# A decoder step's early tiles: the gates' sends stand in the first attention, the copy of old rows in the delta stage, half of tile 0's output projection between the heads

**Profile.** One profiled execution on the slowest core, in us unless ns is written; L12 is line 12 of the kernel. 1 busy time (PEld: TensorE's weight loads), 2 busy tenths in 40 slices (PEclk: granted clock), 3 DMA queues, 4 the chain that ended last, 5 costly groups with the idle time before them and its releaser, 6 DMA issues. The chain is left out here.

```text
span 2247.2 us, 19282 instructions
## 1 busy us (share of the span) xinstructions
PE 1601.4 (71%) x5404; PEld 837.9 (37%) x5404; DVE 1466.8 (65%) x3504; ACT 493.6 (22%) x1351; POOL 829.6 (37%) x733
## 2 busy tenths in 40 slices
PE   5999679667437687676677775767666666668767
PEld 3548569654213332243232342323323333322311
DVE  3224444342588769878689887699577676773854
ACT  1222332111115222242112440112111120211211
POOL 0001125120044444344334443334765647542442
PEclk9999779665769898888888997898778788887989
DMA  4201200024388999899999899999899999998997
GB/s 184 76 4 38 72 1 1 5 89 177 104 367 347 380 418 414 325 379 412 390 419 408 343 420 397 363 419 407 314 402 419 379 418 384 414 387 339 386 420 315
DMA packets 111985, 670.53 MB, mean 298 GB/s; under 512 B 13196, under 2 KB 18604, under 8 KB 42056
## 3 DMA queue, kind: packets, MB, share of 16 engines
q0 software_dynamic: 83456, 587.24, 64.8%
q1 hardware_dynamic: 28424, 82.07, 9.9%
HBM read 662.18 MB, written 10.59 MB: 299 GB/s over the span
## 5 line engine op out<-in xcount | busy, mean ns | idle before, releaser
L1711 POOL DMA_INDIRECT ex_uv<-in_peer_uv_dram,ex_pick x544 | 672.4, 1236 | 940.6 <-PE ex_out L1801 439.0
L1801 PE MATMUL ex_out<-ex_uv,ex_diag 128*128 128x512 f32 (+1 forms) x1404 | 773.1, 695 | 327.5 <-ACT ex_diag L1783 295.4
L1726 DVE CUSTOM_DVE_ANT_0 ex_uv<-ex_uv,ex_xn 128x1024 f32<-128x1024 f32 x544 | 657.3, 1220 | 171.2 <-DMA ex_uv<-in_peer_uv_dram,ex_pick 160.9
L1801 PEld LDWEIGHTS ex_out<-ex_uv,ex_diag 128*128 128x128 f32 (+1 forms) x1404 | 276.2, 210 | 761.0 <-ACT ex_diag L1783 469.2
L1745 DVE SCALAR_TENSOR_TENSOR ex_hres<-ex_uv,ex_w,ex_hres 128x1024 f32<-128x1024 f32 x193 | 246.4, 1277 | 0.0
L1771 ACT ACTIVATE ex_ge<-ex_dots 128x2 f32<-128x2 f32 x272 | 55.3, 203 | 821.4 <-DVE ex_dots L1726 821.2
L1783 ACT ACTIVATE ex_diag<-sc_ident,ex_w 128x128 f32<-128x128 f32 x319 | 124.5, 391 | 199.4 <-DVE ex_w L1736 199.2
L1926 PE MATMUL r_pq<-ex_ring,r_xnT 128*128 128x512 f32 (+1 forms) x160 | 84.9, 676 | 23.2 <-DMA ex_ring<-in_peer_wq_dram 12.6
L1164 POOL DMA_INDIRECT sa_region<-in_cache_rows_dram,sa_page_row x64 | 68.6, 1072 | 21.4 <-issue 19.2
L1926 PE MATMUL r_acc<-ex_ring,mx_mixA 128*128 128x512 f32 (+1 forms) x80 | 43.3, 686 | 44.4 <-DMA ex_ring<-in_w_o_dram 44.3
L398 PE MATMUL pj_acc<-sw_w_rest,sh_mixX 128*128 128x512 f32 (+3 forms) x160 | 64.5, 546 | 0.0
(11 more groups left out here) (452 smaller groups left out, 2120.2 us busy)
## 6 DMA issues: line engine op xcount, KB each, us to landing
ex_ring<-in_w_o_dram SPq DMA_DIRECT2D x40, 512.0 KB, 13.0
ex_ring<-in_peer_wq_dram SPq DMA_DIRECT2D x40, 512.0 KB, 7.7
ex_uv<-in_peer_uv_dram,ex_pick POOLq DMA_INDIRECT x544, 11.3
pj_w_conv<-in_w_in_dram SPq DMA_DIRECT2D x3, 2048.0 KB, 7.9
sw_w_rest<-in_w_in_dram SPq DMA_DIRECT2D x5, 912.0 KB, 16.9
as_win<-in_win_rows_dram SPq DMA_DIRECT2D x8, 512.0 KB, 8.0
out_dram<-in_state_win_kv_dram SPq DMA_DIRECT2D x1, 4064.0 KB
sg_cs<-in_w_in_dram SPq DMA_DIRECT2D x3, 912.0 KB, 9.8
```

The costliest lines, as they stand in the source:

```text
L1711: pool.indirect_dma_start(self.uv[:, j % SLOTS, :], None, self.I["peer_uv"], bass.IndirectOffsetOnAxis(self.pick[:, m % 2, k:k + 1], 0))\
L1726: dve.tensor_tensor_reduce(u, u, self.xn[:, m % 2, :], 1.0, 0.0, ALU.mult, ALU.add, self.dots[:, n // BATCH % 2, at:at + 1])\
L1801: mm = pe.matmul(self.out[0:r, half, :], self.diag[:, i % D_SLOTS, 0:r], self.uv[:, s, c:c + 512], start=(j == ours[0]), stop=(j == ours[-1]))
```

**Timings so far.**

- time, median of 3 runs: 2246.5 us
- time of the profiled execution: 2248.9 us
- its span: 2247.2 us
- mean granted TensorE clock: 0.844
- PE busy: 1601.4 us (71%)
- DVE busy: 1466.8 us (65%)
- POOL busy: 829.6 us (37%)
- ACT busy: 493.6 us (22%)
- keys_stage: from 490.85 us
- first attention: from 514.6 us
- first route stage: from 547.8 us

**Computes.**

```python
xn = rmsnorm(x, norm1)
h = xn @ w_in                                   # one input projection for both groups of heads
...
o, s_new = gated_delta_chunked(q, k, v, gdec, beta, s0)          # group A, 4 heads of 128
o_g = (rmsnorm(o, gdn_norm) * silu(z)).reshape(B, L, 512)
gates = sigmoid(h[..., OFF_NG:].reshape(B, L, G, P, 3))
o_n = gates[..., 0:1] * o_cmp + gates[..., 1:2] * o_slc + gates[..., 2:3] * o_win   # group B, 8 heads of 64
new_win = concat([win_buf, win_new])[:, -wb:]   # most of it is a copy of old rows
hres = x + concat([o_g, o_n], axis=-1) @ w_o    # ONE output projection, 1024 x 1024
y = hres + peer(rmsnorm(hres, norm2), peer_wq, peer_subkeys, peer_u, peer_v)
# peer: for every token 8 heads x 16 of 16384 experts; rows u and v of each are gathered
```

**Change tried.** Three things move. The copy of the sample's old window rows (4064 KB, DRAM to DRAM) is issued at the start of the delta stage instead of at the end of keys_stage. The 4 sends that store the sample's gates to DRAM, and the 16 that bring them back in another order, leave keys_stage; SP issues them in the first attention, behind that stage's own transfers. Behind them it fills the ring with the second four chunks of the output projection, since the first four are now used there: after every second head of tile 0's attention, TensorE adds one of the four chunks that belong to the delta heads (mixG) into the experts' accumulator `ex.out`. The route stage of tile 0 then does the other four chunks (mixA) into the same accumulator, and VectorE adds the residual from it.

```diff
@@ delta stage, SP
             sp.dma_start(dtb[:, :], I["gdn_dt_bias"].to_broadcast([P, GH])).then_inc(small_in, 16)
+            sp.dma_start(O["win_sample"][0, :, 0:WIN - DEC_SEQ], I["state_win_kv"][0, :, DEC_SEQ:WIN])\
+                .then_inc(stored, 16)
             sp.dma_start(s0[:, :, :, :], I["state_gdn"][0].rearrange("b h k v -> k b h v")).then_inc(s0_in, 16)
...
-            sp.wait_ge(stored, 16 * (2 * TILES + DEC_BATCH + 1))
+            sp.wait_ge(stored, 16 * (2 * TILES + DEC_BATCH + 2))
@@ keys_stage, SP
             sp.dma_start(S.bias_w[:, :], I["bias_w"]).then_inc(S.bias_in, 16)
-            sp.wait_ge(gate_ok, 1)
-            for t in range(DEC_SEQ):
-                sp.dma_start(scratch["gates"][t], S.gates[t:NSAMP:DEC_SEQ, TILES - 1, :]).then_inc(gate_out, 16)
-            sp.wait_ge(gate_out, 16 * DEC_SEQ)
-            for t in range(DEC_SEQ):
-                for bb in range(DEC_BATCH // SEQS):
-                    sp.dma_start(S.gates_s[t:32 * SEQS:DEC_SEQ, bb, :],
-                                 dram(scratch["gates"], (t * DEC_BATCH + SEQS * bb) * 24, [[3, SEQS * NH], [1, 3]]))\
-                        .then_inc(S.gates_in, 16)
-            sp.dma_start(O["win_sample"][0, :, 0:WIN - DEC_SEQ], I["state_win_kv"][0, :, DEC_SEQ:WIN])\
-                .then_inc(S.rows_out, 16)
@@ attend_prompt_stage, m == 0, SP
                 ex.weights(sp, W_SLOTS)
                 sp.dma_start(ex.keys[:, :, :].rearrange("p h n -> p (h n)"), I["peer_keysT"]).then_inc(ex.keys_in, 16)
+                for t in range(DEC_SEQ):
+                    sp.dma_start(ex.gates_dram[t], S.gates[t:NSAMP:DEC_SEQ, TILES - 1, :]).then_inc(gate_out, 16)
+                sp.wait_ge(gate_out, 16 * DEC_SEQ)
+                for t in range(DEC_SEQ):
+                    for bb in range(DEC_BATCH // SEQS):
+                        sp.dma_start(S.gates_s[t:32 * SEQS:DEC_SEQ, bb, :],
+                                     bass.AP(ex.gates_dram.tensor, (t * DEC_BATCH + SEQS * bb) * 24, [[3, SEQS * NH], [1, 3]]))\
+                            .then_inc(S.gates_in, 16)
+                ex.weights(sp, 2 * W_SLOTS)
                 sp.wait_ge(table_in, 16)
@@ attend_prompt_stage, PE
                 if 1 <= i <= NH:
                     turn(i - 1)
+                if m == 0 and i % 2 == 0 and 2 <= i <= 2 * GH:
+                    ex.project_first(pe, i // 2 - 1)
                 ex.pe(pe, at(i + 0.8))
@@ Experts
+    def project_first(self, pe, k):
+
+        pe.wait_ge(self.ring_in[k % W_SLOTS], 16)
+        for part in range(2):
+            mm = pe.matmul(self.out[:, part, :], self.S.mixG[:, k, 0:P], self.ring[:, k % W_SLOTS, part * 512:part * 512 + 512],
+                           start=(k == 0), stop=False)
+        mm.then_inc(self.ring_used, 1)
@@ route_stage
+        mixed = [ex.out[:, i, :] for i in range(2)] if m == 0 else acc
...
-                for k in range(KD):
+                for k in range(GH if m == 0 and first == 0 else 0, KD):
...
-            project(acc, lambda k: S.mixG[:, k, m * P:m * P + r] if k < GH else S.mixA[:, k - GH, 0:r], 0, 0, 0.15)
+            project(mixed, lambda k: S.mixG[:, k, m * P:m * P + r] if k < GH else S.mixA[:, k - GH, 0:r], 0, 0, 0.15)
...
-                last = dve.tensor_tensor(hres[:, c], acc[part][0:r, :], hres[:, c], ALU.add)
+                last = dve.tensor_tensor(hres[:, c], mixed[part][0:r, :], hres[:, c], ALU.add)
```

More of the change, by code:

```diff
@@ L1047, in bias_tables, with keys_stage @@
     return dict(bias_p=bias_p, bias_s=bias_s, bias_w=laid(h, d, d <= WIN))
-def keys_stage(nc, I, O, S, scratch):
+def keys_stage(nc, I, O, S):
     with ExitStack() as ctx:
@@ L1059, in keys_stage @@
         gex_ok = a.sem("gex_ok")
-        qT_mm, kT_mm, qT_ok, kT_ok, cmp_mm, qbd_ok, gz_ok, gate_ok, gate_out = (a.sem(n) for n in (
-            "qT_mm", "kT_mm", "qT_ok", "kT_ok", "cmp_mm", "qbd_ok", "gz_ok", "gate_ok", "gate_out"))
+        qT_mm, kT_mm, qT_ok, kT_ok, cmp_mm, qbd_ok, gz_ok, gate_ok = (a.sem(n) for n in (
+            "qT_mm", "kT_mm", "qT_ok", "kT_ok", "cmp_mm", "qbd_ok", "gz_ok", "gate_ok"))
         chain = a.sem("chain")
         block = ctx.enter_context(nc.Block())
-        def dram(t, offset, dims):
-            return bass.AP(t.tensor, offset, dims)
         @block.sync
@@ L1194, in attend_prompt_stage @@
             row, rowf = a.sb("row", [P, 1], I32), a.sb("rowf", [P, 1])
-            table_in, row_ok = a.sem("table_in"), a.sem("row_ok")
+            table_in, row_ok, gate_out = a.sem("table_in"), a.sem("row_ok"), a.sem("gate_out")
         block = ctx.enter_context(nc.Block(no_gpsimd_drain=True))
@@ L2115, in _ @@
                 ex.stored(sp, m)
-            sp.wait_ge(ex.S.rows_out, 16)
         @block.gpsimd
@@ L2199, in shared_attend @@
     S.region = region
-    S.bias_in, S.gates_in, S.rows_out = a.sem("bias_in"), a.sem("gates_in"), a.sem("rows_out")
+    S.bias_in, S.gates_in = a.sem("bias_in"), a.sem("gates_in")
     S.kT_new, S.v_new = a.sb("kT_new", [P, 2, NSAMP]), a.sb("v_new", [NSAMP, 2, P])
@@ L2249, in decoder_step @@
             shared_attend(nc, whole, S)
-            keys_stage(nc, I, O, S, scratch)
+            keys_stage(nc, I, O, S)
         ex = Experts(nc, whole, I, O, S)
+        ex.gates_dram = scratch["gates"]
         n0 = 0
```

**Effect.** Faster: a run takes 0.72% less time than it did.

The changed kernel takes 2232.18 us (median of 12 runs, 2217.29 to 2240.80) against 2246.57 us (12 runs, 2234.07 to 2256.11). The ratio is 0.9928, 95% interval 0.9901 to 0.9956: by the ratio some 16 us (10 to 22) less, while the medians differ by 14.4 us. The profiled execution took 2231.94 us, with a span of 2230.1 us.

The account below looks back on a forecast made before the run. The head is one serial chain whose gain shifts the gather-bound rest: 11.9 us from keys_stage plus some 3 from the projection gives 2231.5 us, or 2240.5 at clock 0.50. Set between, 11 us in all: 2235.5 us, range 2227 to 2244.

Parts of the forecast that it names:

- The main cause: End of keys_stage: with the gate sends gone, the first attention starts near 502.8 instead of 514.68 us, 11.9 us earlier.
- the sends cost nothing in the attention: First attention: the gate sends have some 30 us of SP's time that nobody waits for, so they cost nothing.
- the copy costs nothing beside the delta stage: Delta stage: its transfers are few, so the copy issued beside it should cost nothing.
- the likelier branch: First attention: dense chunks lift the clock, attention and route gain some 3 us, 2231.5 us; held somewhat likelier.
- the projection is nearly a swap: Route stage loses 7.0 us; the attention gains four chunks, 7.03 us at full clock or 14.1 us at the low one.
- two cases: Attention's clock: if lifted, some 3 us gained, 2231.5 us; if it stays at 0.50, 7 us net cost, 2240.5 us.
- TensorE as busy all through the attention: First attention: TensorE is busy all the time at granted clock 0.50, so chunks put in there add to it.
- the half left in the route stage: Route stage: 15.8 us become some 8.75, since the remaining half starts at the low clock; 7.0 us go.
- the copy's move looks free: Copy moved from the end of keys_stage to beside the delta stage, whose transfers are few: should cost nothing.
- the way to a slower result: First attention: chunks at 0.50 wait for ring slots behind the gate sends, some 20 us longer, about 2258 us; slower 0.04.
- the head's gain: Head up to tile 0's first picks is one serial chain; what it gains should shift the gather-bound rest as a whole.

**Why the prediction was right.**

The forecast was 2235.5 us, 2227 to 2244, with even chances of a gain over 0.5% and a change within 0.5%. The measured median is 2232.18 us, and the ratio 0.9928 is clear of no change.

**The main cause: SyncE's issue of 16 small sends held the barrier at the end of keys_stage.** The prediction gave this 11.9 us, from the gap between that stage's last computation and the next stage's first matmul, where about 1.2 us would stay. The gap went from 13.1 to 1.0 us. With the sends and the copy moved and the projection left in the route stage, the kernel took 2232.17 us against 2242.93 us (ratio 0.9946, interval 0.9919 to 0.9973). With only the 16 sends that bring the gates back moved, the stage up to the attention went from 23.77 to 13.28 us, though the stores to DRAM and the wait for them stayed in it. So 10.5 of the 12.2 us that the stage lost are the 16 sends, whose issue took 10.33 us; the copy's issue gave 0.95 us, measured alone, and the stores with their wait the rest. The round trip by itself reached only 0.6 us beyond the last computation, but it set when the sends could start: SP had issued the stores by 496.63 us and waited until 502.28. By an estimate from these rows, 16 sends begun at 496.63 us would end near 507 instead of 512.6; no run tried it.

**Right: the sends cost nothing in the attention.** That stage took 33.20 us with the 16 sends beside its heads, 33.21 without. That the copy costs nothing beside the delta stage was forecast too; it is not shown to a few us, since the end of that stage varies by 15 us between executions.

**Right, and the likelier branch: the projection is nearly a swap, which gains if the clock rises.** The prediction had two cases, 2231.5 us with a rise of the granted clock and 2240.5 us without, and set its figure between them. The rise came: before the first chunk the heads ran at a granted clock of 0.50, after it at 1.00; four matmul records of a head's scores fell from 1.22 to 0.71 us, and a chunk from 3.62 to 1.88 us. The Trainium skill says in "TensorE: Matmul & The Clock Gate", Part 1, that the throttled state is the default and that activity releases it; these rows agree with that. They add that the chunks made the difference: before the change TensorE was busy for 10.00 of 10.00 us from 522 to 532 us and stayed at 0.50. The rise does not always last: in the other two kernels with chunks between the heads the fourth chunk was slow again, 3.31 and 3.39 us.

The attention paid 2.7 us for the chunks and the route stage gave back 5.6, so the two gained 2.9 us, where the prediction had some 3. That they agree so well is in part luck, because both terms came out smaller than forecast, some 4 and 7.0 us: the chunks took 9.3 us in all instead of 7.0, the heads gave back 6.6 us of it instead of some 3, and the route stage gave less. The gain is shown by stages and not by time. With the projection and the copy's move, and the sends left where they were, attention and route gained 2.5 us, and the ratio was 0.9977 (0.9958 to 0.9996), of which the copy's own 0.95 us could be the low end. With the sends and the copy moved and the projection left in the route stage the median was the same as that of the whole change. The prediction also read TensorE as busy all through the attention; it was so for 10.00 of 10.00 us from 522 to 532, where chunks would go, but for 6.28 of 8.00 us from 514 to 522 and 1.12 of 6.00 us from 542 to 548.

**A term off in this execution: the half left in the route stage.** It was put at 8.75 us, against 15.8 us for both halves, and took 10.01 us, because it ran at the low clock until about 546 us, 6 us instead of some 3.5. The 15.8 us add up two rows that overlap; from start to end it was 15.6. So the route stage gave 5.6 us and not 7.0. The change isn't what made this half slow: with the projection moved and the sends left in keys_stage it took 8.66 and 8.71 us, and with all eight chunks in the route stage the first four took 8.75 to 9.86 us. What decides when the clock rises there stays open.

**Missed: the copy's move looks free and is what the projection needs.** The prediction treated it as costless and of no weight. Alone it gave 0.95 us. But with the projection put between the heads and the copy left at the end of keys_stage, the kernel became slower, 2255.74 us (ratio 1.0060, 1.0039 to 1.0082): the weights' loads, issued behind 4064 KB of copy on the same queue, landed after 23.7 us, TensorE waited 13.60 us for the first chunk, and the attention took 51.50 us. With the copy moved too the loads landed in 6.2 us and the attention took 37.64 us. This is close to the way to a slower result that the prediction named, about 2258 us with chunks waiting some 20 us for ring slots (its own terms, 2240.5 and 20, add up to 2260.5), but it put the waits down to the gates' sends; the copy makes the slots late. What counted was the place behind the copy and not the size of a load: 32 KB issued right behind it landed after 22.3 us, and after 4.3 us with the copy gone. In "DMA: Bandwidth & Descriptors", section on queues, rings and completion order, the Trainium skill says that each DMA engine takes the descriptors of a ring in order. The landing times agree: 25.2 us in the kernel before, 7.6 us with the copy alone taken away from in front of them. No run put the copy on another queue.

**Does the head's gain reach the end?** The first gather came 14.4 us earlier, counted from the start of keys_stage, and the medians differ by 14.4 us; with 10 to 22 us by the ratio's interval, the closeness is more than the times can show. The profiled spans differ by 17.1 us, which need not be the change alone: in the last route stage the profiled execution of before waited 8.31 us for a chunk of the query weights, and that of after did not wait there. Single executions of one kernel differ by up to 1%, 2234.07 to 2256.11 us before, so in one pair of executions 12 us can be read only stage by stage.

**What to carry to other kernels.**

Where stages end in a barrier of all engines, look for the queue that still issues transfers when the last computation is done: 16 transfers of 0.2 KB cost 10.33 us of issue here, and all of it was critical, because they started after the last computation, until they moved beside work that waits for nothing in them. Before a consumer moves earlier, read from issue to landing what its loads stand behind; a bulk copy that harmed nobody became a 13.60 us wait as soon as the weights were needed sooner. Work moved into a stage that runs at the low clock must be priced at both clocks: here the granted clock rose behind the first moved matmuls, from 0.50 to 1.00, and by the stages' lengths that made a swap into a gain of 2.9 us.

**What the runs showed that was not expected.**

The delta stage ends at very different times although its program is the same but for the copy's issue: keys_stage started at 482.26, 486.23 and 490.85 us in the executions without the copy beside the delta stage, and at 491.39, 492.17, 494.04 and 497.07 us in those with it. Up to 400 us the granted clock differs little (0.66 to 0.72 from 300 to 330 us, 0.96 to 1.00 from 330 to 400). From 400 to 460 us it was 0.87, 0.78 and 0.69 in those without the copy there, in the order of their ends, and 0.63 to 0.66 in those with it. The first line is the execution that ended first (only the projection moved), the second the one that ended last (projection and copy moved):

```profile
400.00:460.00 60.00, 43.71 (x305) 39.66 (x304) 20.27 (x58) 8.81 (x36) 6.41 (x12) 0.87 0.02 5
```

```profile
400.00:460.00 60.00, 44.87 (x248) 40.91 (x247) 15.75 (x42) 8.82 (x36) 4.71 (x9) 0.63 0.02 5
```

PE is about as long busy in both, 43.71 and 44.87 us, with 305 and 248 instructions done. The three without the copy all ended ahead of the four with it. Whether the copy shifts the odds stays open: seven executions don't tell it. A steady cost of that size does not fit the times, since the kernels with the copy moved gained about what their later stages gained, or more (between the medians 10.8 us with sends and copy moved, against 8.7 us up to the first gather; 14.4 against 14.4 with the whole change; 7.2 against 3.5 with projection and copy).

The copy also holds SP in its new place: with the whole change the first store behind it in the delta stage took 24.62 us to issue, and 5.86 us before. It writes a result to DRAM, which nothing in that stage reads.

SP's issue of the same 16 sends took 10.0 to 10.3 us in six kernels and 22.49 us where only they were moved and stood behind the copy and the attention's loads with no wait in between; the first of the 16 took 9.23 us of that.
